# Activations and phase area moved to 64 bytes behind a multiple of 256 from the weight rings

### What is the reference?

```python
def swiglu(h, w_gu, w_down):
    gu = h @ w_gu
    g, u = jnp.split(gu, 2, axis=-1)
    return (jax.nn.silu(g) * u) @ w_down

def first_block(...):
    ...
        h = modulate(rms_norm(x, pre_mix_g[layer]), sh_m, sc_m)
        y = gmlp_mixer(h, ...)          # layer 0; fox_mixer(h, ...) in layer 1
        x = x + g_m[:, None, :] * rms_norm(y, post_mix_g[layer])
        h = modulate(rms_norm(x, pre_ffn_g[layer]), sh_f, sc_f)
        y = swiglu(h, ffn_w_gu[layer], ffn_w_down[layer])
        x = x + g_f[:, None, :] * rms_norm(y, post_ffn_g[layer])
    ...

def second_block(...):
    ...
        u = rmsnorm(h, norm_in[i])
        proj = u @ w_in[i]
        ...                             # mLSTM -> hm, sparse attention -> ha
        h = h + jnp.concatenate([hm, ha], axis=-1) @ w_out[i]
        h = h + (p[i] @ w_ple[i]) * jax.nn.sigmoid(h @ w_ple_gate[i])
    return rmsnorm(h, norm_final)
```

### What was edited?

Three additions to the running address, and nothing else: 64 bytes ahead of `hh`, 64 more ahead of `ident`, and 192 ahead of the phase area. Everything that is placed relative to `h_at` or `ph` moves with them. The rings and `x_tok` stay.

```diff
         w_lo = place("w_lo", [P, RING, KU, COLS], F32R, at=ring_at)
         w_hi = place("w_hi", [P, RING, KU, COLS], F32R)
         x_tok = place("x_tok", [P, NB, D])
+        cursor[0] += 64
         h_at = cursor[0]
         hh = place("hh", [P, DC, T], F32R)
         hl = place("hl", [P, DC, T], F32R)
+        cursor[0] += 64
         ident = place("ident", [P, P])
         tri = place("tri", [P, P])
         tri_t = place("tri_t", [P, P])
...
         turn_in = place("turn_in", [P, 32])
         turn_out = place("turn_out", [P, 32])
-        ph = cursor[0]
+        ph = cursor[0] + 192
         room = 229344 - ph
         assert room >= 99 * K, room
```

### What does the profiler show before the change?

One profiled execution on the slowest core, in us unless ns is written; L12 is line 12 of the kernel. 1 busy time (PEld: TensorE's weight loads), 2 busy tenths in 40 slices (PEclk: granted clock), 3 DMA queues, 4 the chain that ended last, 5 costly groups with the idle time before them and its releaser, 6 DMA issues. The chain is left out here.

```text
span 1913.9 us, 26927 instructions
## 1 busy us (share of the span) xinstructions
PE 1870.6 (98%) x10342; PEld 1578.0 (82%) x10342; DVE 789.8 (41%) x1390; ACT 731.7 (38%) x1201; POOL 957.2 (50%) x552
## 2 busy tenths in 40 slices
PE   7999999999999999999999999999999999999998
PEld 4997888888888878978578888888886988876998
DVE  5676543544334235545744101000137871227223
ACT  4324324422221245455846222222254332458235
POOL 2535653555554445475533555554353444557652
PEclk9999999999999999999999999999999999999999
DMA  9554543565656422335522333333232334321232
GB/s 344 197 182 162 167 156 107 176 188 185 197 180 209 154 88 79 96 91 141 157 69 78 99 98 91 95 99 111 78 96 68 94 100 106 90 81 40 71 104 92
DMA packets 224057, 239.93 MB, mean 125 GB/s; under 512 B 15988, under 2 KB 183708, under 8 KB 223564
## 3 DMA queue, kind: packets, MB, share of 16 engines
q1 hardware_dynamic: 219124, 222.54, 37.9%
q10 hardware_dynamic: 4824, 15.88, 2.5%
HBM read 235.51 MB, written 2.87 MB: 125 GB/s over the span
## 5 line engine op out<-in xcount | busy, mean ns | idle before, releaser
L866 POOL TENSOR_TENSOR w_lo<-raw,w_hi 128x1024 fp32r<-128x1024 f32 (+1 forms) x296 | 719.3, 2444 | 489.1 <-ACT w_hi L859 473.8
L1638 PE MATMUL acc<-hh,w_hi 128*128 128x512 f32 (+1 forms) x1472 | 553.1, 376 | 7.8 <-POOL w_lo L866 3.6
L1638 PE MATMUL acc<-hh,w_lo 128*128 128x512 f32 (+1 forms) x1472 | 546.9, 372 | 0.0
L1638 PE MATMUL acc<-hl,w_hi 128*128 128x512 f32 (+1 forms) x1472 | 546.8, 371 | 0.0
L859 ACT ACTIVATE w_hi<-raw 128x1024 fp32r<-128x1024 f32 (+1 forms) x292 | 303.9, 1052 | 396.9 <-DMA raw<-in_ffn_w_down 153.7
L1638 PEld LDWEIGHTS acc<-hh,w_hi 128*128 128x128 f32 x1472 | 277.8, 189 | 66.1 <-issue 16.5
L1638 PEld LDWEIGHTS acc<-hh,w_lo 128*128 128x128 f32 x1472 | 277.8, 189 | 48.0
L1638 PEld LDWEIGHTS acc<-hl,w_hi 128*128 128x128 f32 x1472 | 278.1, 189 | 45.8
L2199 DVE SCALAR_TENSOR_TENSOR ada_wide<-ada_raw,c_act,ada_wide 128x1024 f32<-128x1024 f32 x84 | 157.3, 1872 | 148.1 <-DMA ada_raw<-in_ada_w 118.3
L1638 PE MATMUL acc<-w_hi,hh 128*128 128x256 f32 x672 | 190.9, 284 | 0.0
L1638 PE MATMUL acc<-w_hi,hl 128*128 128x256 f32 x672 | 190.4, 283 | 0.0
(11 more groups left out here) (551 smaller groups left out, 2798.5 us busy)
## 6 DMA issues: line engine op xcount, KB each, us to landing
raw<-in_ffn_w_gu SPq DMA_DIRECT2D x176, 256.0 KB, 3.2
raw<-in_w_in SPq DMA_DIRECT2D x52, 512.0 KB, 3.6
ada_raw<-in_ada_w SPq DMA_DIRECT2D x50, 512.0 KB, 6.2
raw<-in_ffn_w_down SPq DMA_DIRECT2D x44, 512.0 KB, 3.7
raw<-in_a_w_in SPq DMA_DIRECT2D x32, 512.0 KB, 3.8
ada_raw<-in_ada_w ACTq DMA_DIRECT2D x30, 512.0 KB, 4.8
raw<-in_a_w_out SPq DMA_DIRECT2D x16, 512.0 KB, 3.7
ada_raw<-in_kv_ada_w SPq DMA_DIRECT2D x16, 512.0 KB, 5.4
```

The source lines that it names most:

```text
L866: eng.tensor_tensor(w_lo[:, s, part, :], raw[:, s, part, :], w_hi[:, s, part, :].bitcast(F32), ALU.subtract).then_inc(w_split, 1)
L1638: ins = pe.matmul(out, w, x, start=first and n == 0, stop=last and n == len(pairs) - 1, skip_group_check=check)
```

### How long did it take before?

| what | us |
|---|---|
| median of three runs | 1917.83 (1916.91 to 1919.65) |
| profiled execution, own time | 1915.63 |
| profiled execution, span | 1913.9 |
| TensorE busy (products) | 1870.6 (98%) |
| TensorE weight loads, busy | 1578.0 (82%) |
| GpSimd busy | 957.2 (50%) |
| VectorE busy | 789.8 (41%) |
| ScalarE busy | 731.7 (38%) |

### What was expected?

The prediction took TensorE to bound the kernel nearly everywhere. With 0 us on TensorE and a microsecond or two either way in the chains between stages, it forecast 1917.5 us, range 1902 to 1929.

### Did it help?

New time over old: 1.0028, so close to no change.

The kernel became slower: 1922.15 us median (1919.94 to 1924.14) against 1916.78 us (1915.02 to 1919.65) of the kernel before in the same comparison. The ratio is 1.0028, with a 95% interval of 1.0021 to 1.0035; that is 4.0 to 6.7 us. The profiled execution took 1922.52 us, with a span of 1920.8 us against 1913.9.

A forecast was written before the change was run, and what follows sets the result against it.

The forecast's parts named there:

- no change as the likeliest outcome: Whole kernel: chance 0.50 for no change, against 0.27 for faster and 0.23 for slower.
- TensorE bounds the kernel: Nearly everywhere: TensorE busy 1870.6 of 1913.9 us, and 195 to 200 of every 200 from 200 to 1800 us.
- only the spacing of its products could move the time: The change matters only through product spacing or short chains between stages; the chains were given a microsecond or two either way.
- that remainder: Time per product beyond its columns: about 0.0135 us (32 cycles) in the gate-up stage, about 0.0133 in the 256-column stage.
- a fixed price of switching weights: Reading of the time left over per product, unchanged by length or role, as not an address clash; 0 us on TensorE.
- The rival it named: New placement costs 4 cycles (0.0017 us) on about 9000 products: about 15 us more, near 1933; slower overall had 0.23.
- The mirror rival: The left-over time is itself a clash and goes: up to 120 us gained, near 1798 us; faster overall had 0.27.

### Why was the prediction wrong?

The prediction gave 1917.5 us and no change as the likeliest outcome; the kernel took 1922.15 us against 1916.78 before, inside the range of 1902 to 1929 but 0.28% slower, clear of noise.

The main cause is the spacing of TensorE's products, that is the step from the start of one to the start of the next. Before the change the tile that is loaded into the array and the tile that streams past it lay at the same place modulo 256 bytes; the change put 64 bytes between them. Where 512 columns stream, the change widened the step: from 227.1 to 229.3 ns in 3648 products with weights loaded and the normalised activation streaming, and from 227.2 to 233.4 ns in 1632 products with a block of the phase area (tiles that live in one stage only) loaded and weights streaming, +18.0 us together. Where 256 columns stream it narrowed the step: from 119.9 to between 116.1 and 117.0 ns in 3551 products, -11.8 us. The difference is +6.2 us, and 4.0 to 6.7 us were measured. With the phase area alone displaced the kernel took 1924.86 us against 1916.96, +7.9 us, where its steps give +8.1, above all the +10.1 us of the products with 512 weight columns and the -2.5 of those with 256. The normalised activation's own share of the whole change, +7.9 us with 512 columns and -9.3 with 256, is then gone.

Point by point:

- That TensorE bounds the kernel and that only the spacing of its products could move the time was right. From 400 to 600 us it was as full as before and got through 888 products instead of 898.
- The step that failed: each product took 32 cycles more than its columns (226.7 ns for 512 columns is 544 cycles at 2.4 GHz, 119.9 ns for 256 is 288), and that remainder was the same for both lengths and with the operands' roles exchanged; the prediction read it as a fixed price of switching weights which an address cannot change, and so put TensorE's part at 0 us. But all 8831 large products in that trace had their two operands at one and the same distance modulo 256, namely 0. A remainder that is constant over lengths and roles, at one placement, says nothing of another placement. A kernel in which only TensorE ran, with the activation at twelve offsets, showed the step for 512 columns at 226.7 ns at 0, 229.1 at 64 and 233.2 at 192 with weights loaded, and 113.5 to 120.0 ns for 256.
- The rival it named, that equal placement avoids a clash and the new one costs 4 cycles on each of about 9000 products (+15 us, near 1933 us and so outside its own range), was right in direction for the long streams and missed the sign for the short ones. Measured were 5 cycles on 3648 products, 15 cycles on 1632, and a gain of 7 to 9 cycles on 3551.
- The mirror rival, that the remainder is itself a clash at equal placement and goes away altogether, did not come about. For 512 columns none of the twelve offsets came below the 226.7 ns of offset 0; for 256 columns the best fell to 113.5 ns, still above the 106.7 ns of 256 cycles at 2.4 GHz (at equal placement 256 more columns cost 226.7 - 119.9 = 106.8 ns, one cycle each).

That the distance and not the address decides in this kernel is shown by a run with every tile, rings included, moved by the same 64 bytes: 1916.91 us and the steps of before, 227.1 and 120.0 ns. The Trainium skill says in "SBUF — State Buffer", section "SBUF: two separate sides", that on the engine side only the port pair shared by VectorE and GpSimd causes contention and that TensorE never waits on anyone. As far as they go the runs agree with that: with every other engine at rest the steps for 512 columns were 226.7, 229.1 and 233.3 ns, against 227.1, 229.3 and 233.4 in the kernel, so the 2.4 and 6.6 ns that displacement by 64 bytes costs arise in TensorE's own products. In "TensorE: Matmul & The Clock Gate", section "Step-by-step: what each phase is for", the Trainium skill calls the two read ports independent, one for the streamed operand and one for the weight load. The steps here hang on where the two operands lie to each other, so for float32r products that does not hold in full.

What stays open is the mechanism: why a streamed tile 64 bytes behind the loaded one costs 2.4 ns and one 64 bytes ahead 6.6, why a short stream gains from what a long one loses, and why displaced products of 256 columns stand at 113.3 ns in some stretches and at 117.8 in others. With the normalised activation moved alone the kernel took 1917.97 us where its steps give about 1913.6; its mean granted clock, 0.9950 against 0.9957, is about 1.3 us of that, and the rest is open.

### What carries over to other kernels?

Where TensorE is full, hand-placed tiles are part of its speed: 64 bytes of displacement were worth 1 to 3% of a product here, with both signs. Keep the two tiles that meet in long float32r products (512 columns) at distance 0 modulo 256, the placement that none of the measured ones beat, and try a displacement only where 256 columns stream. To judge such a change, compare the starts of products stage by stage; the total hides a gain of 12 us and a loss of 18.

### What did the runs show of the hardware?

- In float32r products of 512 columns the step depends on the distance modulo 256 of the streamed tile behind the loaded one: 226.7 ns at 0, 229.1 at +64, 233.2 at -64, with weights loaded and with tokens loaded. The distances 32, 96, 128, 160 and 224 took 232.4 to 234.3 ns.
- With 256 columns the equal placement is the slow one: 119.9 ns at 0 and 120.0 at 256, against 117.8 at 64 and 113.8 at 192 with weights loaded. With tokens loaded, offsets of 64 and 192 both gave 117.8, and weights displaced by 64 instead gave 113.3, though that is the distance of the offset 192. In the kernel after, one pair of tiles had 117.8 ns at 130 us and 113.3 at 1510 us. So the distance alone does not settle the step.
- Small changes of spacing went with changes of the granted clock: the profiled execution after the change shows 0.97 from 1750 to 1800 us, where that of before shows 1.00. Both have attention products there, and a wait of 1.9 us for ScalarE just ahead of them or in them. No run isolated this.
